# Moving the first expert's down weights one place in the load queue of a MoE layer

### Which function is being tuned?

```python
def expert_choice_ffn(u, router_w, w_gate, w_up, w_down):
    b, n, d = u.shape
    cap = max(1, CAPACITY_FACTOR * n // N_EXPERTS)
    affinity = jax.nn.softmax((u @ router_w).astype(jnp.float32), axis=-1)
    gate, idx = lax.top_k(jnp.swapaxes(affinity, 1, 2), cap)
    sel = jax.vmap(lambda ub, ib: ub[ib])(u, idx)
    hdn = jax.nn.silu(jnp.einsum('becd,edf->becf', sel, w_gate)) * jnp.einsum('becd,edf->becf', sel, w_up)
    out = jnp.einsum('becf,efd->becd', hdn, w_down) * gate[..., None]
    y = jax.vmap(lambda ib, ob: jnp.zeros((n, d), ob.dtype).at[ib.reshape(-1)].add(ob.reshape(-1, d)))(idx, out)
    return y.astype(u.dtype)
```

### What was edited?

The six loads of expert 0's down weights are issued ahead of expert 1's eight gate and up loads instead of behind them. Nothing else differs.

```diff
                 if L:
                     raw_gate_up(0, False)
+                    raw_down(0, False)
                     raw_gate_up(1, True)
-                    raw_down(0, False)
                     with sp.Fori(2, NE) as e:
                         raw_gate_up(e, True)
                         raw_down(e - 1, True)
```

### Where does the old version spend its time?

How to read it: one execution, slowest core, us unless ns; L and a number is a source line. 1 busy time by engine, 2 the same in 40 slices (tenths; PEclk the granted TensorE clock), 3 DMA queues, 4 the chain that set the end, 5 groups by cost and what they waited for, 6 DMA issues and landing times.

```text
span 3272.1 us, 33341 instructions
## 1 busy us (share of the span) xinstructions
PE 2750.0 (84%) x11611; PEld 1690.7 (52%) x11611; DVE 1986.9 (61%) x2478; ACT 1283.2 (39%) x1858; POOL 432.4 (13%) x478
## 2 busy tenths in 40 slices
PE   5999989677966999999998599897794987777783
PEld 3557655454854777777776348464563322222221
DVE  1998465886646899999996598748864111111112
ACT  3010222624555788778775401225353211111111
POOL 0221002441012210000001110005310000000001
PEclk9999999888977999999999799999896999999997
DMA  6655211003655999999997523010065999999996
GB/s 246 221 188 193 88 47 39 13 1 104 206 199 215 374 373 378 383 375 378 379 380 249 208 66 103 27 51 13 20 212 210 382 400 399 403 404 401 402 405 236
DMA packets 212366, 766.77 MB, mean 234 GB/s; under 512 B 18382, under 2 KB 60430, under 8 KB 212270
## 3 DMA queue, kind: packets, MB, share of 16 engines
q1 hardware_dynamic: 190631, 691.61, 55.2%
q0 software_dynamic: 18880, 68.30, 6.7%
q10 hardware_dynamic: 2759, 5.60, 0.5%
HBM read 727.66 MB, written 37.78 MB: 234 GB/s over the span
## 4 chain that ended last, share of the span: by engine, by line
PE 61%; DVE 13%; DMA 11%; SPq 8%; ACT 4%; issue 2%; POOL 0%; DVEq 0%; ACTq 0%; POOLq 0%
PE PS L929 23%; PE PS L703 16%; SPq L611 7%; DMA wraw<-in_exp_w_gate 6%; PE PS L888 6%; PE PS L715 4%; PE PS L976 3%; PE PS L636 2%; DVE cacc L1592 2%; DMA wraw<-in_exp_w_down 2%; DVE GB L1674 1%; PE PS L872 1%; DVE acc L1562 1%; PE PS L780 1%; PE PS L665 1%
## 5 line engine op out<-in xcount | busy, mean ns | idle before, releaser
L1802 DVE TENSOR_TENSOR wlo<-wr,whi 128x1408 fp32r<-128x1408 f32 (+1 forms) x427 | 593.9, 1454 | 53.9 <-ACT whi L1345 53.8
L703 PE MATMUL PS<-uT,wslot 128*128 128x512 f32 (+1 forms) x1792 | 622.1, 507 | 5.1 <-ACT uT L1176 4.7
L1345 ACT CAST whi<-wr 128x1408 fp32r<-128x1408 f32 (+1 forms) x432 | 507.9, 1241 | 44.5 <-PE PS L929 37.7
L703 PEld LDWEIGHTS PS<-uT,wslot 128*128 128x128 f32 x1792 | 341.9, 193 | 264.5 <-issue 230.3
L1592 DVE SCALAR_TENSOR_TENSOR cacc<-vT,par,cacc 128x783 f32<-128x783 f32 (+1 forms) x464 | 430.0, 927 | 16.5
L976 PE MATMUL PS<-wraw,selF 128*64 128x512 f32 (+1 forms) x1536 | 337.9, 581 | 104.1 <-DMA wraw<-in_exp_w_up 64.3
L976 PEld LDWEIGHTS PS<-wraw,selF 128*64 128x64 f32 x1536 | 105.6, 140 | 327.8 <-issue 187.1
L1876 DVE TENSOR_TENSOR gB<-PS,gB 64x1408 f32<-64x1408 f32 x16 | 25.9, 1616 | 368.6 <-ACT gB L1416 368.6
L2120 POOL TENSOR_TENSOR eps<-masks 128x1 f32<-128x1 f32 x64 | 41.1, 642 | 1363.0 <-DVE idg L1796 982.1
L929 PE MATMUL PS<-whi,shi 128*96 128x512 f32 (+1 forms) x768 | 207.2, 378 | 11.9 <-DVE slo L1818 11.9
L976 PE MATMUL PS<-wraw,hT 128*64 128x512 f32 x704 | 183.7, 611 | 31.8 <-DMA wraw<-in_exp_w_down 27.4
(11 more groups left out here) (282 smaller groups left out, 3819.8 us busy)
## 6 DMA issues: line engine op xcount, KB each, us to landing
wr<-in_exp_w_gate SPq DMA_DIRECT2D x128, 704.0 KB, 7.3
wr<-in_exp_w_up SPq DMA_DIRECT2D x128, 704.0 KB, 7.5
wr<-in_exp_w_down SPq DMA_DIRECT2D x176, 512.0 KB, 5.5
wraw<-in_exp_w_gate SPq DMA_DIRECT2D x64, 1408.0 KB, 22.9
wraw<-in_exp_w_up SPq DMA_DIRECT2D x64, 1408.0 KB, 24.6
wraw<-in_exp_w_down SPq DMA_DIRECT2D x80, 1024.0 KB, 20.8
aslot<-in_ada_w SPq DMA_DIRECT2D x43, 1024.0 KB, 6.8
wslot<-in_w_in SPq DMA_DIRECT2D x40, 1024.0 KB, 8.0
```

The source lines that it names most:

```text
L703: m = pe.matmul(seg_banks(u, s), wv[:, k, (i % 2) * P:(i % 2 + 1) * P], uT[:, k, SEG[s][0]:SEG[s][0] + SEG[s][1]], start=k == 0, stop=k == ...
L1345: act.copy(whi[:, slot, 0:width], wr[:, slot, 0:width]).then_inc(S("hi_made"), 1)
L1802: TT(wlo[:, slot, 0:width], wr[:, slot, 0:width], whi[:, slot, 0:width].bitcast(F32), ALU.subtract).then_inc(S("lo_made"), 1)
```

### How fast was the old version?

| | before |
|---|---|
| median of 3 runs | 3265.67 us (3265.13 to 3266.25) |
| profiled execution, own time | 3273.88 us |
| its span | 3272.1 us |
| PE busy | 2750.0 us (84%) |
| DVE busy | 1986.9 us (61%) |
| ACT busy | 1283.2 us (39%) |
| moved over the span | 766.77 MB, mean 234 GB/s |
| second layer's gate loads | 64 of 1408 KB, median 22.9 us to landing |
| second layer's down loads of two units | 80 of 1024 KB, median 20.8 us to landing |

### What was predicted before the run?

The prediction took the second layer's experts to be bound by weight transfers: 14.3 us saved, less 3 us given back and 0.5 us for loads running out, about 11 us, giving 3255 us, range 3251 to 3261 us.

### What happened to the run time?

Run time stayed within half a per cent, down by 0.28%.

| | before | after |
|---|---|---|
| median | 3266.18 us (10 runs, 3264.8 to 3270.77) | 3257.82 us (10 runs, 3254.71 to 3260.92) |
| ratio, 95% interval | | 0.9972 [0.9963, 0.9982] |
| profiled execution, own time | 3273.88 us | 3256.89 us |
| its span | 3272.1 us | 3255.1 us |
| PE busy | 2750.0 us (84%) | 2734.2 us (84%) |

The kernel is faster by 0.28%, 9.1 us by the ratio (5.9 to 12.1), 8.4 us by the medians.

A forecast was written before the change was run, and what follows sets the result against it.

The forecast's parts named there:

- the stage is bound by transfers: Second layer's experts: weight transfers keep the DMA engines busy throughout at 403 GB/s, with PE busy 77 of 100 us.
- the down weights fit into the gap: Before the second expert's first load: 5.77 MB of first expert's down weights go into the gap, shortening the stream 14.3 us.
- the stage's tail stays as it is: End of the second layer's expert stage: its tail, like PE's work, was to stay unchanged.
- 2 to 4 us are given back: Ahead of PE's start: second zero store and first gather share engines with the down weights, restart 2 to 4 us later.
- the gather as the exposed one: Ahead of PE's start: the first gather (3.84 us) has no slack, the second zero store (5.73 us) nearly 5 us.
- the second expert's loads might run out: Just before PE releases slots for the third expert's loads: at most a microsecond lost, 0.5 us in the sum.
- The way to a slower kernel: Store and gather each queue behind the down transfers, restart 18.3 us later, about 3270 us; slower by over 0.2%: 0.03.

### Why was the prediction right, and where it was off?

The main cause. The second layer's experts last as long as their weight transfers, and before the change the DMA engines stood idle for part of the time while the first expert waited for its tokens (they moved nothing between 2525 and 2530 us). The change moves 5.77 MB of down weights into that gap, and the stream behind it is shorter by the time of those bytes: from the issue of the second expert's first load to that of the last down loads it takes 617.0 us instead of 631.5, at 401 GB/s and with the DMA engines busy throughout in both. With the new order kept but the loads held out of the gap, the kernel took 3268.5 us beside 3266.7 us before (ratio 1.0005, 0.9996 to 1.0014): the order itself gives 1.3 us at the most.

- That the stage is bound by transfers, with PE following: right. PE is busy 504 of 631.5 us there. In the run with the new order and the loads held out of the gap PE waited 4.4 us for the second expert's weights, where it does not wait in the kernel before, and even this did not move the end.
- That the down weights fit into the gap and that this is worth 14.3 us: right; the stream was 14.6 us shorter in the trace. With three of the six pairs of units moved, 3.15 MB, it was 8.4 us (7.9 by 401 GB/s).
- That the stage's tail stays as it is: right, 101.2 us against 101.5.
- That 2 to 4 us are given back, because the second zero store and the first gather share the engines with the down loads: the mechanism was right, the size was not. The next loads started 5.1 us later. This is the term that was mis-sized. Its parts: the prediction counted the gather as the exposed one and the store as covered by nearly 5 us of slack. It was the other way round. The stores took 2.9 and 6.3 us longer, 9.2 together, overran the 4.9 us of slack and sent the gather out 4.0 us later; the gather, by then nearly alone, took 3.98 us instead of 3.84. The first of the two stores was not counted at all, though the second waits for it. And PE took 5.0 us instead of 4.0 for its first pair of weights, as its clock rose later; the prediction had no term for this.
- That the second expert's loads might run out, for half a microsecond: no such loss shows in the sum, as the stream shrank by no less than the bytes are worth.
- The way to a slower kernel, a restart some 18 us late because the store and the gather queue behind the down loads: it did not happen. The engines shared their time, and the second store landed 2.3 us ahead of the last down load. Its size was also too large: that load landed 1.9 us after the gather went out, so most of the 14.3 us had passed beside DVE's choice of the tokens.

The sum of the trace is 14.6 - 5.1 + 0.3 = 9.8 us (the 0.3 is the tail), the forecast was about 11, the times give 9.1 (5.9 to 12.1).

Whether the give-back can be avoided by order alone: two runs say only in part. With the down loads held until both stores had landed, the gather took 7.5 us instead of 3.8 and PE started only 0.5 us earlier than in the changed kernel. With both stores issued at once and no wait for them ahead of the gather, PE started 1.6 us earlier. Both kernels were about 11 us faster than the one before (0.9966 and 0.9965), with intervals that overlap that of the changed kernel (0.9963 to 0.9982). With only half of the down loads ahead, the stores landed within the slack and PE started where it did before, but the kernel gained 4.9 us and not 9.1, as half the bytes were still in the stream. Bytes in the gap were worth more than the delay that they caused.

The Trainium skill, "DMA: Bandwidth & Descriptors", section "Queues, rings and completion order", says that each DMA engine takes turns between the queues that it has work for, a packet at a time. The trace agrees: between 2517 and 2524 us, with the second store and the down loads under way, POOL's queue moved 1.51 MB and SP's 1.44 MB. That store needed 5.7 us alone and took 12.0 beside the loads.

### What carries over to other kernels?

Where a stage is bound by transfers, look for the last moment before it at which the DMA engines stand idle, and for loads that need no wait but stand in the queue behind one that does. What they move in that gap comes off the end at the full rate. Then follow every small transfer in the gap on which the stage's start hangs, with all those ahead of it in the same chain of waits, and count each at about twice its time while the loads run, as the store and the gather here took; only what is left after their slack is lost.

### What did the runs show of the hardware?

The small transfers beside loads: a 1536 KB store took 5.7 us alone and 12.0 us beside the down loads, a gather of 64 rows 3.8 us alone and 7.5 us beside them. Much of this is a later start: by the packets in the traces, the first of the store's moved 1.3 us after its issue alone and 4.1 us beside the loads, the first of the gather's 1.7 and 4.2 us.

PE's clock rose from 1.2 to 2.4 GHz at different moments after the same kind of start. In the 20 us ahead of it PE did little more than eight small transposes, at granted clock 0.50. In windows from PE's first product on, the kernel before:

```profile
2535.05:2537.05 2.00, 2.00 (x6) 0.77 (x8) 0.00 (x0) 0.00 (x0) 0.95 (x2) 0.50 0.15 25
2537.05:2539.05 2.00, 2.00 (x10) 0.66 (x8) 0.00 (x0) 0.00 (x0) 0.00 (x0) 0.79 0.32 115
2539.05:2541.05 2.00, 2.00 (x12) 0.70 (x10) 0.00 (x0) 0.00 (x0) 0.00 (x0) 1.00 0.50 76
```

and with half of the down loads ahead, where PE started only 0.2 us later after the first weight load:

```profile
2536.03:2538.03 2.00, 2.00 (x6) 0.76 (x8) 0.00 (x0) 0.00 (x0) 0.95 (x2) 0.50 0.17 27
2538.03:2540.03 2.00, 2.00 (x6) 0.46 (x4) 0.00 (x0) 0.00 (x0) 0.00 (x0) 0.50 0.36 113
2540.03:2542.03 2.00, 2.00 (x8) 0.70 (x6) 0.00 (x0) 0.00 (x0) 0.00 (x0) 0.50 0.00 0
```

The first pair took 4.0 to 4.1 us in the four traces without down loads in the gap and 4.5 to 5.0 us in the four with them. The clock rose 2.8 to 3.0 us after PE's first product in the former and 3.8, 5.4, 6.0 and 6.1 us after it in the latter. What decides this was not tested; it is one trace of each kernel, and the difference of up to 1 us is a fifth of the give-back.

Six short loads of 8 partitions each (352 KB in all) took 8.5 us in the midst of the stream and brought the rate down to 125 and 258 GB/s in two windows of 5 us, in which the DMA engines are nevertheless shown busy (1.10 and 0.97). Their packets of 4 KB took 0.55 us each on average, where such packets take 0.16 us later in the stream. The Trainium skill, "DMA: Bandwidth & Descriptors", section "Why a DMA increments its semaphore by 16 and not by 1", says that a transfer uses as many engines, up to 16, as divide its slowest dimension, so that such a load would run on 8 of them. The trace agrees: between 2610 and 2614 us about eight of these packets are under way at once. Why each of them took over three times as long is not shown.
